# A new order and new batches for GpSimd's operand sums in a gated-MLP layer in split float32

## The chip, the cores and the metric

One NeuronCore of a Trainium2 chip. The metric is the device time of one execution in microseconds (us). Lower is better.

## The reference

One layer over x of 2048 tokens by 1024 features, float32: a chunked spatial-gating mixer, then a dense MLP, then a last RMSNorm.

```python
h = rmsnorm(x, norm_mix_g)
u, v = split(gelu(h @ a_w_in))              # a_w_in 1024 x 2048
v = rmsnorm(v, a_v_g)
s = einsum('gts,bnsgc->bntgc', tril(a_w_s), v) + a_b_s      # 128 x 128 per group
x = x + (u * s) @ a_w_out                   # 1024 x 1024
h = rmsnorm(x, norm_mlp_g)
a = relu(h @ mlp_w1)                        # 1024 x 4096
x = x + (a * a) @ mlp_w2                    # 4096 x 1024
return rmsnorm(x, final_g)
```

## The kernel before

Every large product is made of three matmuls of float32r parts, high by high, high by low and low by high (`PASSES`). ScalarE (ACT) rounds an operand to its high part, VectorE (DVE) subtracts it to get the low part, and TensorE (PE) multiplies. The last three products (`a_w_out`, `mlp_w1`, `mlp_w2`) also use a seven-product scheme in place of eight block products: the operands of a step are either blocks of the matrices or sums of blocks. Steps 2 to 5 of each seven (`S2, S1, S3, S4` on the activation side, `T2, T1, T3, T4` on the weight side) need such sums.

The tokens are four blocks of 512 (`q` = 0 to 3), two of them a pair. The order of PE is: block 0, block 1, output product of pair 0 (`out_pe`), block 2, block 3, output product of pair 1, then the up product (112 steps `g`, seven for each of `UP` = 16 units `u`; units 0 to 7 are token pair 0, units 8 to 15 pair 1), then the down product (56 steps). Each engine has its program written out by hand and runs it strictly in that order; semaphores join them.

GpSimd (POOL) has two kinds of work, in one program:

- **Jobs.** The list `jobs` (L294) has 44: four `wo`, sixteen `w1` (unit c of the weight `mlp_w1` needs its jobs 2c and 2c+1), four `x` for each token pair (`s_jobs[0]`, `s_jobs[1]`), sixteen `w2`. `add_up(n)` (L498) does one: wait until the job before is stored (there is one buffer, `job`), load 1 MB from device memory, four additions of 128x512, store 1 MB. `next_jobs(count)` does the next `count` of the list.
- **Row scales.** `rstd` (L489) turns four sums of squares into reciprocal roots, a pair of tiny operations for each of four tiles. `v_rstd` is needed by the gating, `x1_rstd` by `norm_x1` (L961) on DVE, which scales the rows of the attention result ahead of the transposes that feed the MLP.

POOL's program runs over q: some jobs, `rstd` of v, more jobs, and after an odd q the `rstd` of x1 for both blocks of the pair. Then it runs over the units u of the up product, some jobs at the start of each.

Who waits for these: `norm_x1` waits for `x1_rstd`, PE's `x1_transposes(q, half)` waits for `norm_x1` (semaphore `x1n_ready`, all four tiles). For blocks 0 and 1 the transposes lie inside block 2 (`first_v_end`, `second_v`), the first of them after 48 matmuls of block 2. For blocks 2 and 3 they lie ahead of steps g = 2 to 5 of the up product (L1428 to L1430). A job of kind `x` can only start when the transposed rows of its pair are stored (`x1T_stored`).

SyncE (SP) issues the loads. Of each pair's activation operands `up_operand(b, i)` (L318) loads one; for the sums it first waits for `job_stored` to reach the last `x` job of the pair, and everything behind it in SP's program waits as well. On DVE, `norm_x1(2)` stands ahead of the low parts that step g = 2 needs (`split_u(2)`, `split_x(0, 2)`):

```python
        for g in range(SECOND):
            c, i = g // STEPS, g % STEPS
            ahead(g)              # DVE: split_u(g + 2)
            ...
            renew(g)              # DVE: split_x(0, g + 2) for g < 5
```

Of the kernel before, what the change touches and what calls it, by code (L numbers as in the profile page):

```python
# [31 lines left out]
def build(nc: bass.Bass, x, xT, gains_T, final_g, a_w_in, a_w_s, a_b_s, a_w_out,  # L32
          mlp_w1, mlp_w2, out):
    _, L, D = x.shape
    F = mlp_w2.shape[1]
    G = a_w_s.shape[1]
# [127 lines left out]
    with ExitStack() as ctx:  # L164
# [94 lines left out]
        def step_done(g, j=None):  # L259

            j = width(g) - 1 if j is None else j
            return 4 * FIRST + (2 * g if g < SECOND else 4 * g - 2 * SECOND) + j + 1
# [27 lines left out]
        w1_jobs = [("w1", c, k) for c in range(2 * CHUNKS) for k in range(2)]  # L290
        w2_jobs = [("w2", c, k) for c in range(CHUNKS) for k in range(KU)]
        s_jobs = [[("x", b, k) for k in range(KU)] for b in range(PAIRS)]
        wo_jobs = [("wo", 0, k) for k in range(KU)]
        jobs = wo_jobs + w1_jobs[:8] + s_jobs[0] + w1_jobs[8:12] + s_jobs[1] + w1_jobs[12:] + w2_jobs  # L294

        def sums_stored(kind, index):
            return 16 * (max(n for n, job in enumerate(jobs) if job[:2] == (kind, index)) + 1)
# [8 lines left out]
        def x_squares(q):  # L306
            return q * TT

        def v_squares(q):
            return (BLOCKS + 4 * (q // 2) + q % 2) * TT  # L310

        def x1_squares(q):
            return v_squares(q) + 2 * TT
# [166 lines left out]
        def _(pool):  # L480
# [8 lines left out]
            def rstd(sq, before, ms, ms_done, r, r_done, n, tiles=TT, plus=eps):  # L489
                for t in range(tiles):  # L490
                    pool.wait_ge(squares, before + t + 1)
                    pool.tensor_tensor(ms[:, t:t + 1], sq[:, t:t + 1], plus[:, t:t + 1], ALU.add)\
                        .then_inc(ms_done, 1)
                    pool.wait_ge(ms_done, n * tiles + t + 1)
                    pool.tensor_tensor(r[:, t:t + 1], ms[:, t:t + 1], minus_half[:, t:t + 1], ALU.pow)\
                        .then_inc(r_done, 1)
# [51 lines left out]
            def next_jobs(count):  # L548
                nonlocal n
                for _ in range(count):  # L550
                    if n < len(jobs):
                        add_up(n)
                        n += 1

            for q in range(BLOCKS):
                next_jobs((1, 1, 1, 0)[q])
                rstd(v_sq, v_squares(q), v_ms, v_ms_done, v_rstd, v_rstd_done, q)
                if q == 0:
                    for later in range(1, BLOCKS):
                        cols = slice(later * TT, (later + 1) * TT)  # L560
                        rstd(x_sq[:, cols], x_squares(later), x_ms[:, cols], x_ms_done, x_rstd[:, cols],
                             x_rstd_done, later)
                next_jobs((2, 5, 3, 5)[q])
                if q % 2:
                    for h in range(2):
                        cols = slice(h * TT, (h + 1) * TT)
                        rstd(x1_sq[:, cols], x1_squares(q - 1 + h), x1_ms[:, cols], x1_ms_done, x1_rstd[:, cols],
                             x1_rstd_done, q - 1 + h)

            for u in range(UP):  # L570
                pool.wait_ge(products, step_done(u * STEPS))
                if not UP // PAIRS - 2 <= u <= UP // PAIRS:
                    next_jobs(2 if u < 4 or 9 <= u < 14 else 1)


            for half, cols, i in FIRST_PARTS:
# [916 lines left out]
```

## Time and profile before

| | |
|---|---|
| median of 3 runs | 1789.84 us (1789.38 to 1790.38) |
| the profiled execution | 1790.38 us, its span 1787.9 us |
| PE busy | 1775.5 us, 99% of the span |
| DVE, ACT, POOL busy | 64%, 44%, 26% |
| mean granted TensorE clock | 0.999 of full speed |
| bytes moved | 451.68 MB, 253 GB/s |

The span runs from the first to the last instruction. The time has 2.5 us more than the span. Busy shares of PE count matmuls that overlap, so a busy PE says only that it never stood without one.

### The profile page before, as it was taken

Reading aid. Unit: us, or ns where it says so; the run is one execution under the profiler, and the core shown is the slowest. Engines: PE = TensorE matmul, PEld = TensorE weight load, DVE = VectorE, ACT = ScalarE, POOL = GpSimd, SP = SyncE. Lnnn points to the kernel's source line nnn. Section 1 sums busy time; section 2 is a strip of 40 time slices with the busy share of each in tenths; the row PEclk is TensorE's granted clock in tenths of the full one; section 3 lists DMA queues with packets and bytes.
Section 4 is the critical chain, followed back from the end, with each engine's and each line's share of the span. In section 5 each row is a group of like instructions: output and inputs, shape, how many; then the busy total and the mean of one; then the engine's idle time right before and its main releaser. Section 6 shows DMA issues by size and latency. Waiting matters only on the chain.

```text
span 1787.9 us, 20071 instructions
## 1 busy us (share of the span) xinstructions
PE 1775.5 (99%) x8036; PEld 1475.2 (83%) x8036; DVE 1141.8 (64%) x1136; ACT 786.4 (44%) x862; POOL 462.9 (26%) x418
## 2 busy tenths in 40 slices
PE   9999999999999999999999999999999999999998
PEld 7888888888888888888788888888888888888886
DVE  3564994474886655664765665575766666866665
ACT  5925235535246544434644334454433335333332
POOL 2444442242334333330013333320242002000002
PEclk9999999999999999999999999999999999999999
DMA  9555668653679888887878888999877455755552
GB/s 362 226 193 176 253 225 298 230 178 118 242 251 366 288 298 283 278 265 240 306 254 276 276 283 293 328 396 340 298 266 277 188 189 212 261 194 199 204 198 97
DMA packets 135452, 451.68 MB, mean 253 GB/s; under 512 B 8128, under 2 KB 9152, under 8 KB 119616
## 3 DMA queue, kind: packets, MB, share of 16 engines
q1 hardware_dynamic: 101344, 323.77, 51.1%
q0 software_dynamic: 27344, 101.19, 16.0%
q10 hardware_dynamic: 6672, 25.44, 3.8%
q8 instruction: 63, 1.03, 0.2%
q14 instruction: 29, 0.24, 0.0%
HBM read 320.35 MB, written 130.02 MB: 252 GB/s over the span
## 4 chain that ended last, share of the span: by engine, by line
PE 97%; DVE 1%; ACT 1%; DMA 1%; issue 0%; ACTq 0%; DVEq 0%; POOLq 0%; POOL 0%
PE bank L1451 67%; PE bank L1261 14%; PE bank L1412 9%; PE bank L1250 5%; PE bank L1314 1%; PE bank L1283 1%; DMA hT_raw<-in_xT 1%; PE bank L1317 0%; DVE Y L1188 0%; ACT x_hi L620 0%; DVE Y L1159 0%; ACT hT_hi L698 0%; DVE w_lo L919 0%; DVE x_lo L936 0%; ACT w_hi L605 0%
## 5 line engine op out<-in xcount | busy, mean ns | idle before, releaser
L1451 PE MATMUL bank<-x_hi,u_hi 128*128 128x512 f32 x896 | 349.1, 390 | 1.6 <-DVE c L1159 1.6
L1451 PE MATMUL bank<-x_hi,u_lo 128*128 128x512 f32 x896 | 348.6, 389 | 0.0
L1451 PE MATMUL bank<-x_lo,u_hi 128*128 128x512 f32 x896 | 348.6, 389 | 0.0
L1451 PE MATMUL bank<-d_hi,a_hi 128*128 128x512 f32 x896 | 348.5, 389 | 0.0
L1451 PE MATMUL bank<-d_lo,a_hi 128*128 128x512 f32 x896 | 348.5, 389 | 0.0
L1451 PE MATMUL bank<-d_hi,a_lo 128*128 128x512 f32 x896 | 348.5, 389 | 0.0
L925 DVE TENSOR_TENSOR u_lo<-u_raw,u_hi 128x1024 fp32r<-128x1024 f32 x112 | 148.5, 1326 | 169.6 <-ACT u_hi L610 169.5
L1159 DVE TENSOR_TENSOR Y<-bank,Y 128x512 f32<-128x512 f32 x208 | 137.5, 686 | 174.1 <-PE bank L1451 174.0
L615 ACT ACTIVATE d_hi<-d_raw 128x2048 fp32r<-128x2048 f32 x56 | 107.5, 1919 | 296.9 <-DMA d_raw<-w2sum 162.0
L919 DVE TENSOR_TENSOR w_lo<-w_raw,w_hi 128x2048 fp32r<-128x2048 f32 x45 | 107.9, 2402 | 146.8 <-ACT w_hi L605 146.8
L1451 PEld LDWEIGHTS bank<-x_hi,u_hi 128*128 128x128 f32 x896 | 168.2, 188 | 36.9 <-DVE u_lo L925 2.3
L1451 PEld LDWEIGHTS bank<-d_lo,a_hi 128*128 128x128 f32 x896 | 168.2, 188 | 34.9
L1451 PEld LDWEIGHTS bank<-x_hi,u_lo 128*128 128x128 f32 x896 | 168.2, 188 | 34.9
L1451 PEld LDWEIGHTS bank<-d_hi,a_hi 128*128 128x128 f32 x896 | 168.2, 188 | 34.9
L1451 PEld LDWEIGHTS bank<-d_hi,a_lo 128*128 128x128 f32 x896 | 168.2, 188 | 34.9
L1451 PEld LDWEIGHTS bank<-x_lo,u_hi 128*128 128x128 f32 x896 | 168.2, 188 | 34.8
L610 ACT ACTIVATE u_hi<-u_raw 128x1024 fp32r<-128x1024 f32 x112 | 118.2, 1057 | 165.2 <-DMA u_raw<-in_mlp_w 105.3
L931 DVE TENSOR_TENSOR d_lo<-d_raw,d_hi 128x2048 fp32r<-128x2048 f32 x56 | 131.9, 2355 | 23.1 <-ACT d_hi L615 23.1
L523 POOL TENSOR_TENSOR job<-job 128x512 f32<-128x512 f32 x36 | 64.4, 1788 | 294.0 <-DMA job<-in_mlp_w 268.3
L942 DVE TENSOR_TENSOR a_lo<-a_raw,a_hi 128x2048 fp32r<-128x2048 f32 x56 | 131.9, 2354 | 8.6 <-ACT a_hi L624 8.6
L624 ACT ACTIVATE a_hi<-a_raw 128x2048 fp32r<-128x2048 f32 x56 | 107.4, 1918 | 55.8 <-DMA a_raw<-a2s 55.8
L842 ACT ACTIVATE c<-bank 128x512 f32<-128x512 f32 x96 | 56.9, 597 | 148.8 <-PE bank L1451 137.7
(125 smaller groups left out, 2793.3 us busy)
## 6 DMA issues: line engine op xcount, KB each, us to landing
a_raw<-a2s SPq DMA_DIRECT2D x56, 1024.0 KB, 7.4
a2s<-sums SPq DMA_DIRECT2D x32, 1280.0 KB, 9.5
job<-in_mlp_w POOLq DMA_DIRECT2D x32, 1024.0 KB, 9.3
u_raw<-w1sum SPq DMA_DIRECT2D x64, 512.0 KB, 5.1
d_raw<-w2sum SPq DMA_DIRECT2D x32, 1024.0 KB, 4.9
w_raw<-in_a_w_in SPq DMA_DIRECT2D x31, 1024.0 KB, 5.8
u_raw<-in_mlp_w SPq DMA_DIRECT2D x48, 512.0 KB, 5.4
d_raw<-in_mlp_w SPq DMA_DIRECT2D x24, 1024.0 KB, 5.1
```

The costliest lines, as they stand in the source:

```text
L610: act.activation(u_hi[g % SLOTS][:, :, :], u_raw[g % SLOTS][:, :, :], ACT.Copy)\
L615: act.activation(d_hi[d % SLOTS][:, :, :], d_raw[d % SLOTS][:, :, :], ACT.Copy)\
L624: act.activation(a_hi[d % SLOTS][:, :, :], a_raw[d % SLOTS][:, :, :], ACT.Copy)\
L919: dve.tensor_tensor(w_lo[s][:, :, :], w_raw[s][:, :, :], f32(w_hi[s][:, :, :]), ALU.subtract)\
L925: dve.tensor_tensor(u_lo[s][:, :, :], u_raw[s][:, :, :], f32(u_hi[s][:, :, :]), ALU.subtract)\
L931: dve.tensor_tensor(d_lo[s][:, :, :], d_raw[s][:, :, :], f32(d_hi[s][:, :, :]), ALU.subtract)\
L942: dve.tensor_tensor(a_lo[s][:, :, :], a_raw[s][:, :, :], f32(a_hi[s][:, :, :]), ALU.subtract)\
L1159: dve.tensor_tensor(rows, bank_of(g, j)[:, :], rows, ALU.add).then_inc(dve_read, 1)
L1250: ins = pe.matmul(banks[j][:, :], stationary(x_part, k, j), moving(y_part, k, j), start=False, stop=k == KU - 1 and n == 2)
L1261: ins = pe.matmul(banks[j][:, :], stationary(x_part, k, j), moving(y_part, k, j), start=first and k == 0 and n == 0, stop=final and k == K ...
L1412: ins = pe.matmul(out_bank(p, i)[j][:, :], stationary[x_part][:, k, j * P:(j + 1) * P], moving[y_part][:, k, :], start=i in (0, 1, 3) and ...
L1451: ins = pe.matmul(bank_of(g, j)[:, :], stationary[x_part][:, k, j * P:(j + 1) * P], moving[y_part][:, k, :], start=i in (0, 1, 3) and k == ...
```

## The change

The list of jobs gets another order, and the numbers of jobs at each place of POOL's program change. Job numbers by place, counted from 0:

| place in POOL's program | before | after |
|---|---|---|
| q = 0, ahead of and behind `rstd` of v | 0; 1, 2 | 0; 1, 2 |
| q = 1, the same | 3; 4 to 8 | 3; 4 to 9 |
| `x1_rstd` of blocks 0, 1 | | |
| q = 2 | 9; 10 to 12 | 10; 11, 12 |
| q = 3 | none; 13 to 17 | 13; 14 to 20 |
| `x1_rstd` of blocks 2, 3 | | |
| units 0 to 5 | 18 to 27 | 21 to 30 |
| units 9 to 15 | 28 to 39 | 31 to 39 |
| after that | 40 to 43 | 40 to 43 |
| the `x` jobs of pair 0, of pair 1 | 12 to 15; 20 to 23 | 16 to 19; 24 to 27 |
| the jobs for the second half of `w1` | 16 to 19, 24 to 27 | 12 to 15, 20 to 23 |

```diff
-        jobs = wo_jobs + w1_jobs[:8] + s_jobs[0] + w1_jobs[8:12] + s_jobs[1] + w1_jobs[12:] + w2_jobs
+        jobs = wo_jobs + w1_jobs[:12] + s_jobs[0] + w1_jobs[12:] + s_jobs[1] + w2_jobs
...
             for q in range(BLOCKS):
-                next_jobs((1, 1, 1, 0)[q])
+                next_jobs(1)
                 rstd(v_sq, v_squares(q), v_ms, v_ms_done, v_rstd, v_rstd_done, q)
...
-                next_jobs((2, 5, 3, 5)[q])
+                next_jobs((2, 6, 2, 7)[q])
                 if q % 2:
                     for h in range(2):
...
                 if not UP // PAIRS - 2 <= u <= UP // PAIRS:
-                    next_jobs(2 if u < 4 or 9 <= u < 14 else 1)
+                    next_jobs(2 if u in (0, 1, 2, 3, 10, 12) else 1)
```

No instruction is added or removed; each job's arithmetic and its bytes stay the same.

## Rows read from the trace of the kernel before

**Rows 1.** The page: engines over the span, granted clock in forty slices
```profile
span 1787.9 us, 20071 instructions
...
PE 1775.5 (99%) x8036; PEld 1475.2 (83%) x8036; DVE 1141.8 (64%) x1136; ACT 786.4 (44%) x862; POOL 462.9 (26%) x418
...
PEclk9999999999999999999999999999999999999999
```

**Rows 2.** Waits of PE: releaser, us in total, times, longest
```profile
PE bank L1420 <- POOL ident L483: 1.6, 1, 1.6
PE bank L1451 <- DVE c L1159: 1.6, 1, 1.6
PE bank L1261 <- DVE hT_lo L948: 1.2, 1, 1.2
PE bank L1261 <- DVE w_lo L919: 0.5, 1, 0.5
```

**Rows 3.** Chain that ended last, start of block 2: start, us, what
```profile
278.79 10.88 PE bank L1261 x48
289.67 1.75 PE bank L1283 x16
```

**Rows 4.** Timeline of POOL around `x1_rstd` of block 0: start, us, what [idle before]
```profile
248.93 0.78 POOL L505 DMA_DIRECT2D job<-in_mlp_w  x1 [4.46 <-DMA w1sum<-job]
260.05 1.56 POOL L523 TENSOR_TENSOR job<-job 128x512 f32<-128x512 f32 x1 [10.34 <-DMA job<-in_mlp_w]
...
266.99 0.74 POOL L539 DMA_DIRECT2D w1sum<-job  x1 [0.30 <-POOL job L529]
271.29 0.18 POOL L492 TENSOR_TENSOR x_ms<-x_sq,eps 128x1 f32<-128x1 f32 x1 [3.56 <-ACT junk L653]
```

**Rows 5.** DMA issues from 266 to 300 us: count, KB, median us to landing
```profile
w1sum<-job POOLq DMA_DIRECT2D x1, 1024.0 KB, 5.5
job<-in_mlp_w POOLq DMA_DIRECT2D x1, 1024.0 KB, 10.0
```

**Rows 6.** Timeline of POOL, jobs 13 to 17 and `x1_rstd` of block 2
```profile
426.51 0.18 POOL L492 TENSOR_TENSOR v_ms<-v_sq,eps 128x1 f32<-128x1 f32 x1 [28.53 <-ACT junk L653]
...
430.99 0.79 POOL L518 DMA_DIRECT2D job<-xs  x1
...
472.19 0.75 POOL L518 DMA_DIRECT2D job<-xs  x1 [4.13 <-DMA xs<-job]
...
501.43 0.77 POOL L505 DMA_DIRECT2D job<-in_mlp_w  x1 [12.68 <-issue]
...
523.38 0.77 POOL L505 DMA_DIRECT2D job<-in_mlp_w  x1 [4.13 <-DMA w1sum<-job]
...
539.49 0.74 POOL L539 DMA_DIRECT2D w1sum<-job  x1 [0.30 <-POOL job L529]
544.29 0.59 POOL L492 TENSOR_TENSOR x_ms<-x_sq,eps 128x1 f32<-128x1 f32 x1 [4.05 <-ACT junk L653]
...
548.20 0.55 POOL L495 TENSOR_TENSOR x_rstd<-x_ms,minus_half 128x1 f32<-128x1 f32 x1
```

**Rows 7.** Timeline of POOL, job 11
```profile
360.30 0.78 POOL L505 DMA_DIRECT2D job<-in_mlp_w  x1 [6.53 <-DMA w1sum<-job]
365.45 1.79 POOL L523 TENSOR_TENSOR job<-job 128x512 f32<-128x512 f32 x1 [4.38 <-DMA job<-in_mlp_w]
...
377.19 0.78 POOL L518 DMA_DIRECT2D job<-xs  x1 [4.15 <-DMA w1sum<-job]
```

**Rows 8.** Chain that ended last, start of the up product
```profile
552.78 10.88 PE bank L1451 x48
563.66 1.75 PE bank L1283 x16
565.41 5.47 PE bank L1451 x24
```

**Rows 9.** Timeline of DVE ahead of step g = 2
```profile
556.76 2.74 DVE L967 TENSOR_SCALAR x<-x,x_rstd 128x1024 f32<-128x1024 f32 x4
559.41 1.22 DVE L925 TENSOR_TENSOR u_lo<-u_raw,u_hi 128x1024 fp32r<-128x1024 f32 x1
560.70 2.29 DVE L936 TENSOR_TENSOR x_lo<-x_raw,x_hi 128x2048 fp32r<-128x2048 f32 x1
...
567.37 1.28 DVE L1159 TENSOR_TENSOR c<-bank,c 128x512 f32<-128x512 f32 x2
```

**Rows 10.** The tile `x_raw`: two lines of ACT, landing of all 14 loads
```profile
L620 ACT ACTIVATE x_hi<-x_raw x14: 1898/1906/1924, 530.3 to 881.4; 128x2048 fp32r<-128x2048 f32 x14
...
L324 ACTq DMA_DIRECT2D x_raw<-xs x7: 326/339/368, 832.0 to 870.5; - x7
...
DMA to landing us min/median/max: 6.4/8.6/14.6
```

**Rows 11.** The tile `job`: one addition (ns min/median/max), landing of all transfers
```profile
L525 POOL TENSOR_TENSOR job<-job x36: 1283/1297/3222, 39.1 to 1357.7; 128x512 f32<-128x512 f32 x36
...
DMA to landing us min/median/max: 4.6/7.2/21.2
```

**Rows 12.** PE's first 7 us in two stretches: busy (matmuls), clock, DMA
```profile
1.50:5.00 3.50, 3.41 (x16) 1.00 0.78 227
5.00:8.60 3.60, 3.56 (x30) 1.00 0.86 285
```

**Rows 13.** Timeline of POOL later: jobs 18, 23 and 27, units 9 and following
```profile
566.09 0.81 POOL L505 DMA_DIRECT2D job<-in_mlp_w  x1
...
681.24 0.75 POOL L518 DMA_DIRECT2D job<-xs  x1 [4.58 <-DMA xs<-job]
...
771.08 0.77 POOL L505 DMA_DIRECT2D job<-in_mlp_w  x1 [5.23 <-DMA w1sum<-job]
...
910.76 0.71 POOL L513 DMA_DIRECT2D job<-in_mlp_w  x1 [121.05 <-PE bank L1451]
...
1199.18 1.26 POOL L581 DMA_DIRECT2D Y<-x1s  x1 [6.03 <-DVE Y L1159]
```

## The prediction, made before the changed kernel was run

> **What bounds the kernel now.** I read the page first [rows 1]: PE is busy for 1775.5 of 1787.9 us and its clock stays at the top in every slice. Then PE's waits [rows 2]: only 4.9 us in all, of which 1.6 us (behind an addition on DVE) lies in the up product and the rest at the start. So there is next to nothing for a better order of jobs to win: at most that 1.6 us, 0.1%. And there is no slack on PE in which a new wait could vanish: each microsecond that PE stands goes straight into the time. The question is then only whether the new batches make something late. For that I read, for each place where other engines wait for POOL, when POOL is done and when PE needs it: the chain of work [rows 3, 8] for PE's side, the timelines of POOL and DVE [rows 4, 6, 7, 9] for the other.
>
> **The change part by part.** Work is only moved, so the sum is one of waits. A job has load, four additions, store, one after the other, and the next job starts when the store has landed.
>
> *Batch of q = 1, one job more (4 to 9) ahead of `x1_rstd` of block 0.* Before, the store of job 8 is issued at 266.99 and `x1_rstd` starts at 271.29, as soon as ACT has the squares [rows 4]. After, job 9 goes in between. The store lands 5.5 us after its issue [rows 5], so job 9 starts at 272.5. Its load took 10.0 us in that stretch [rows 5], job 11's took 5.2 from issue to first addition (360.30 to 365.45) [rows 7], job 8's 11.1 (248.93 to 260.05) [rows 4]; I take 9, near the first of these, whose stretch is the same. The four additions are 1.3 us each at the median [rows 11] and 6.9 together in job 8 (260.05 to 266.99) [rows 4]; I take 5.5, then 1.0 for the issue of the store. POOL is free at 288.0. Four tiles of `rstd` at 0.8 us each, with a slow first, are 3.9 us in all in [rows 6] (544.29 to 548.20, and the last 0.55); I take 3.4, then one tile of `norm_x1` at 0.7 (2.74 for four [rows 9]). All four tiles are scaled at 292.1. PE's transposes start at 289.67 [rows 3]. Stall A: 2.5 us. Bounds: with the 5.2 us load it is nothing (288.3 is before 289.67); with the 11.1 us load and additions of 6.9 it is 6. The scale of block 1 ends 3.2 us after and is not needed until its transposes, three quarters into the third unit of block 2, some 20 us later (a unit of 48 matmuls is 10.88 us [rows 3]): nothing.
>
> *Job 13 ahead of v's `rstd` in block 3.* Jobs 11, 12, 13 take the time in which 10, 11, 12 ran before, and POOL then stood idle for 28.5 us until 426.51, for ACT [rows 6]. Cost nothing; the cover is that idle time.
>
> *Batch of q = 3, seven jobs in place of five ahead of `x1_rstd` of block 2.* This is the main term. Before, five jobs start at 430.99, the fifth at 523.38, so four starts in 92.4 us, or 23.1 each; the fifth needs 16.8 us to the end of its store's issue at 540.23, and `x1_rstd` starts at 544.29 behind the squares [rows 6]. After, everything is 2.5 us later by stall A: job 14 at 433.5, job 18 (the fifth) at 525.9. Two more follow. Their distance is unknown; the shortest start to start is 16.9 us (360.30 to 377.19) [rows 7], the longest in this batch is 29.2 (472.19 to 501.43) [rows 6]. I take 20 for each, nearer the short one, because SP then holds back the five operand loads that stood beside job 17 (below): job 20 starts at 565.9. It needs the 16.8 us of [rows 6], plus 1.3 because the held loads now run beside it: POOL is free at 584.0. `rstd` 3.4, last tile of `norm_x1` 0.7: transposes can start at 588.1. On DVE `split_u(2)` (1.2) and `split_x(0, 2)` (2.3) stand behind `norm_x1(2)` [rows 9], so step g = 2 can start at 591.6. Before, it starts at 565.41 [rows 8], and with stall A at 567.9. Stall B: 23.7 us. Bounds, all by rows: two starts at 16.9 us and the last job at 16.8 give 430.99 + 92.4 + 33.8 + 16.8 + 7.6 = 581.6, a stall of 16; two at 29.2 and a last job of 19.0 (load 11.1, additions 6.9, issue 1.0, as in [rows 4]) give 608, a stall of 43.
>
> *The sums of pair 0, jobs 16 to 19 in place of 12 to 15.* SP waits for them before it loads the operand of step 2, and the loads of steps 3, 4, 5 and 6 and of later weights stand behind it. Job 19 is stored at about 566, the load of `S2` lands 8.6 us later (14.6 at the worst), ACT needs 1.9 [rows 10], DVE 2.3: ready at 579, or 585. That is before 588.1, so it lies under stall B and costs nothing. Without that cover it alone would be a stall of 11 to 17.
>
> *The clock.* PE stands for over 20 us, which it never does before, so no row shows a fall. The start shows the price of coming back [rows 12]: the first 16 small matmuls took 3.41 us, the next 30 took 3.56, so half the pace (1.2 GHz in place of 2.4, though the row's clock column says 1.00) for some 3.5 us, a loss of 1.7. Part of it falls on the 16 transposes, while PE waits for DVE anyway. I take 1.0, between 0 and 1.7. The Trainium skill (TensorE: Matmul & The Clock Gate, "What's actually happening") says that an idle array falls back to half rate and must be busy again before it is released; the trace agrees at the kernel's start.
>
> *The units.* Jobs 21 to 30 run in units 0 to 5. Before, the ten of these units started 22.8 us apart (566.09 to 771.08 for nine steps [rows 13]); now they start at 592 and the last at 797. Of the sums that are read from here on only the `x` jobs of pair 1 come later: their last started at 681.24 [rows 13] and would now be started at 730, and stored by 750, with the first load of pair 1's operands at 832.0 [rows 10]. The second half of the `w1` sums comes earlier in the list than before, and the first three `w2` jobs now run in units 3 to 5. From unit 9 POOL has nine jobs in place of twelve; before, it kept up all the same, as it waited for DVE at 1199.18 for its next task [rows 13]. All this costs and gives nothing; the cover is 80 us and more at each place.
>
> Sum: 2.5 + 23.7 + 1.0 = 27.2 us on the profiled 1790.38, which makes 1817.6. The profiled execution is 0.5 us above the median of the runs, so I say 1817.
>
> **The rivals.**
>
> 1. *Not slower: quick transfers.* If the jobs run at their shortest, the batch of seven ends in time. The rate decides: POOL must be free at 560.3 (567.9 less 7.6 for `rstd`, norm and splits), so 433.5 + 6p + 16.8 = 560.3 and p = 18.3 us per job on the mean. For it: job 11 took 16.9 [rows 7], transfers landed in 4.6 us at best [rows 11], and the held loads leave room. Against: the median landing is 7.2 and the first four distances of this very batch have a mean of 23.1 with the same traffic beside them. Were it so, the time would be 1790. A chance of 3%. The Trainium skill (DMA: Bandwidth & Descriptors, "Anatomy of one DMA") gives 2.0 us plus the bytes over 436 GB/s for a GpSimd transfer, 4.4 us for 1 MB; a job would then take some 15 us and there would be no stall B. The trace shows 4.6 at the best and 7.2 in the middle, so I don't follow it.
>
> 2. *The operand loads are late as well.* Five loads of 1 MB, a store of x1 of 2 MB and job 20's load all start at about 566. If `S1` and `S3` land late, steps 3 and 4 wait too, and DVE, with u, x, sums and `norm_x1(3)` to do in a row, is late behind them. The steps with transposes are 7.2 us apart (1.75 and 5.47 [rows 8]) and DVE needs 3.5 to 7.5 us for each (1.22, 2.29, where there are any 1.28 and 2.74 [rows 9]), so a second wait is at most 5 or so: 1822. Chance 9%.
>
> 3. *Damage downstream.* The jobs of units 0 to 5 run back to back to 813 and meet the weight loads, for which PE has only two steps (11 us by [rows 8]) in hand. Each late load would cost 1 to 3 us; five of them make 1828. Against: before, the same ten jobs in the same units cost PE nothing. Chance 5%.
>
> 4. *Faster.* The 1.6 us of the up product vanishes and no stall comes. Needs rival 1 as well: under 1%.
>
> **How the numbers follow.** The two stalls as worked out, 82%; rivals 9, 5, 3 and under 1%. The prediction is the first: 1817. Its range: stall A from 0 to 6, stall B from 16 to 43 but most of it between 16 and 33 since both late jobs at the longest distance is unlikely, clock 0 to 1.7. Low: 1789.8 + 0 + 16 = 1806. High: 1789.8 + 6 + 33 + 1.7 = 1831, which takes in rivals 2 and 3. A measurement of this kernel tells from no change what is over 0.2%, 3.6 us. Slower by more than that: 96%; within: 3%; faster: 1%.
>
> **What would show it.** In the changed kernel PE has a wait of about 24 us at g = 2 behind DVE (`x` L967 or `x_lo` L936) near 564 to 592, and one of 0 to 6 us at 290. POOL's last job of the batch is stored at about 584, and `x_rstd` follows at once, without a wait for ACT. SP has one long wait for the stored sums ahead of `x_raw`. After 592 PE's pattern is the old one, moved by a constant. The prediction is wrong if jobs 18 to 20 come under 18.3 us apart on the mean of the batch, or if a second wait of PE appears beyond 600.

## The result and the profile after

The changed kernel takes 1834.63 us (median of 4 runs, 1833.72 to 1838.58) against 1790.11 us: a ratio of 1.0251, with an interval of 1.0233 to 1.0269. That is 44.5 us slower, where 27 were forecast (1817, range 1806 to 1831). The direction and both places are right. The size is not: the time lies 3.6 us above the top of the range.

The page of the changed kernel, to set beside [rows 1], has the same instructions in a longer span. Three of its forty slices have less of PE, the seventh (8) and the thirteenth and fourteenth (4 and 7), and the last two of them a lower clock:

```profile
span 1831.7 us, 20071 instructions
...
PE 1780.8 (97%) x8036; PEld 1479.1 (81%) x8036; DVE 1153.2 (63%) x1136; ACT 787.6 (43%) x862; POOL 460.1 (25%) x418
...
PE   9999998999994799999999999999999999999998
...
PEclk9999999999997899999999999999999999999999
```

PE's waits (releaser, us in total, times, longest), beside [rows 2]: a new line comes first, and the 1.6 us of the up product are 1.1.

```profile
PE bank L1283 <- DVE x L967: 39.3, 2, 32.7
...
PE bank L1451 <- DVE c L1159: 1.1, 1, 1.1
```

L1283 are the transposes, L967 is `norm_x1`. The chain that ended last shows who was behind DVE, at each of the two waits. The first, in block 2 (beside [rows 3] and [rows 4]; pieces of waiting for issue are left out):

```profile
272.48 11.51 DMA job<-in_mlp_w
...
289.76 0.75 POOL w1sum L539
...
291.61 1.03 POOL x_rstd L495
...
294.07 0.97 POOL x_rstd L495
...
295.06 0.76 DVE x L967
...
295.96 3.65 PE bank L1283 x16
299.61 8.34 PE bank L1261 x36
307.95 1.75 PE bank L1283 x16
```

Job 9 stands ahead of the row scale as forecast, the 16 transposes start at 295.96 in place of 289.67, and they take 3.65 us in place of 1.75. PE's next transposes come at 307.95 in place of 299.60 (that one is from the same chain before): stall A is 8.35 us.

The second, ahead of g = 2, on POOL's timeline, beside [rows 6]: the start of the batch, then its fifth, sixth and seventh job and the scale behind them. The 17.01 before the addition are POOL's wait for the seventh load.

```profile
439.38 0.81 POOL L505 DMA_DIRECT2D job<-in_mlp_w  x1
...
531.20 0.75 POOL L518 DMA_DIRECT2D job<-xs  x1 [4.13 <-DMA xs<-job]
...
553.54 0.75 POOL L518 DMA_DIRECT2D job<-xs  x1 [4.19 <-DMA xs<-job]
...
575.65 0.75 POOL L505 DMA_DIRECT2D job<-in_mlp_w  x1 [4.13 <-DMA xs<-job]
...
593.40 1.26 POOL L523 TENSOR_TENSOR job<-job 128x512 f32<-128x512 f32 x1 [17.01 <-DMA job<-in_mlp_w]
...
599.68 0.26 POOL L492 TENSOR_TENSOR x_ms<-x_sq,eps 128x1 f32<-128x1 f32 x1
```

And on the chain, beside [rows 8]:

```profile
604.27 0.77 DVE x L967
...
605.08 3.68 PE bank L1283 x16
608.75 6.36 PE bank L1451 x24
615.11 1.75 PE bank L1283 x16
```

Step g = 2 starts at 608.75 in place of 565.41, 43.3 us late; with the slow step itself it is 44.2 us (615.11 against 570.88), and the span ends 43.8 us later. So 8.35 us are lost at the first place, 35.9 at the second, and 0.4 come back later. No other wait of PE is longer than 1.6 us.

The clock is the part that no row before could show. Stretches of the changed kernel: us, PE busy (matmuls), granted clock, DMA share, GB/s.

```profile
289.50:296.00 6.50, 0.04 (x1) 0.77 0.85 260
296.00:299.60 3.60, 3.60 (x17) 0.50 0.38 155
...
580.00:600.00 20.00, 0.00 (x0) 0.50 1.00 404
605.00:608.60 3.60, 3.52 (x17) 0.50 0.00 0
```

The granted clock fell while PE stood: 0.77 on the mean of the first wait, 0.50 in a stretch of the second. In the 16 transposes after each it is 0.50, that is 1.2 GHz, and they ran at half the pace.

### The profile page after: what moved, and what is told of

It reads as the page before. It is cut to its first block, busy times and chain, and to the rows that moved or that the text cites. A ratio compares the mean times of both kernels' runs of the same rounds, so it can differ in the third digit from the quotient of the medians.

```text
span 1831.7 us, 20071 instructions
## 1 busy us (share of the span) xinstructions
PE 1780.8 (97%) x8036; PEld 1479.1 (81%) x8036; DVE 1153.2 (63%) x1136; ACT 787.6 (43%) x862; POOL 460.1 (25%) x418
## 3 DMA queue, kind: packets, MB, share of 16 engines
q8 instruction: 63, 1.03, 0.2%
## 4 chain that ended last, share of the span: by engine, by line
PE 80%; DMA 11%; POOL 6%; issue 1%; DVE 1%; ACT 1%; ACTq 0%; DVEq 0%; POOLq 0%
PE bank L1451 65%; PE bank L1261 11%; DMA job<-in_mlp_w 4%; PE bank L1250 2%; DMA w1sum<-job 2%; DMA job<-xs 2%; DMA xs<-job 1%; POOL job L523 1%; POOL job L529 1%; PE bank L1283 1%; POOL job L527 1%; POOL job L525 1%; DMA hT_raw<-in_xT 1%; PE bank L1314 1%; ACT junk L653 0%
```

## The experiments

Each time is a median of 4 runs with its own runs of the kernel before beside it (1790.3, 1789.9 or 1790.5 us), but for one, as said.

**One part alone: six jobs in the first batch.** The kernel before, old list:

```diff
-                next_jobs((2, 5, 3, 5)[q])
+                next_jobs((2, 6, 2, 5)[q])
```

> The kernel before with one edit: six jobs in place of five ahead of x1_rstd of blocks 0 and 1, the old list. Theory 1 (POOL does its program in order, so x1_rstd is late behind job 9 and PE waits at the first transposes of block 2): the changed kernel's stall there, alone, that is 6.3 us idle and about 2 us of half clock, so 1798 to 1799. Theory 2 (the new order of the list, with its late x sums, makes the loss): 1790, no wait of PE at 290.

1799.16 us, ratio 1.0060 (1.0036 to 1.0084). PE waited once, for 6.8 us, behind the same line. Stall A comes by itself, with no change in the order of the list: theory 1. It costs 8.9 us by the medians and 9.1 by the chain (PE's second transposes of block 2 at 308.74 in place of 299.60).

**The other part alone, in two doses.** The kernel before, old list, six and then seven jobs in the last batch:

```diff
-                next_jobs((2, 5, 3, 5)[q])
+                next_jobs((2, 5, 3, 6)[q])     # and (2, 5, 3, 7)
```

> The kernel before with six jobs in place of five ahead of x1_rstd of blocks 2 and 3, the old list. Theory 1: POOL is free at about 563 in place of 540, x1_rstd ends at 567.5, the transposes start some 5 us late and the clock may fall: 1795 to 1798. Theory 2: 1790, since the x sums are stored as early as before.

> The kernel before with seven jobs in place of five ahead of x1_rstd of blocks 2 and 3, the old list, so the operand loads are not held back and do not stand beside the last job. Theory 1: the seventh job ends at about 582, transposes at 587.5 in place of 563.7, plus 3 us of half clock: 27 us, so 1817; its last job takes 13 to 14 us and not the 23 of the changed kernel. Theory 2: 1790 to 1797.

Six: 1801.62 us, ratio 1.0064 (1.0049 to 1.0079). Seven: 1820.32 us, ratio 1.0168 (1.0152 to 1.0183). The old list pays for the batch as the new one does, so a longer batch is enough for a loss. Six cost 3.6 us more than the top of my expectation, seven 3.3 us more. The chains of the two kernels say why, first of the one with six:

```profile
546.27 15.33 DMA job<-in_mlp_w
```

and of the one with seven:

```profile
544.90 15.41 DMA job<-in_mlp_w
...
574.26 4.98 DMA job<-in_mlp_w
...
590.19 0.77 DVE x L967
...
591.00 3.64 PE bank L1283 x16
594.64 5.47 PE bank L1451 x24
```

The sixth job's load of 1 MB takes 15 us. Beside it stand the last two of SP's five operand loads, a weight and ACT's 2 MB store of x1; in the kernel with six jobs 6.5 MB are moved in its 16 us (546 to 562). The seventh takes 5 us, when PE stands and nothing else is moved. What was expected, less additions of 5.5 and an issue of 1.0, leaves some 10 us for the first (POOL free at 563, job started at 546.27) and 6.5 to 7.5 for the second (a last job of 13 to 14).

The new list can't be run with the old batches: job 19 would stand behind the `rstd` of block 3, which needs squares that ACT makes behind `split_x(0, 2)`, which needs the load of `S2`, which needs job 19. So the order of the list puts job 19, the sixth of the last batch, ahead of the scale of block 3. That follows from the code and was not run.

**The changed kernel with one job less in the last batch.**

```diff
-                next_jobs((2, 6, 2, 7)[q])
+                next_jobs((2, 6, 2, 6)[q])
```

> The changed kernel with six jobs (14 to 19) in place of seven ahead of x1_rstd of blocks 2 and 3. Theory 1: x1_rstd comes at 572 to 576 and no longer decides; SP's load of S2 behind the stored job 19 (575.4) does, ready at about 584.6 against a start of 574: stall A of 8.4 and a stall B of 12 to 13, so 1811. If the late sums cost nothing under any cover: 1798 to 1802.

1822.01 us, ratio 1.0178 (1.0161 to 1.0195). 11 us above my expectation. PE's waits in this kernel are three and not two:

```profile
PE bank L1283 <- DVE x L967: 11.0, 2, 6.5
PE bank L1283 <- ACT x L710: 7.3, 1, 7.3
PE bank L1451 <- issue: 4.1, 1, 4.1
```

The 7.3 us behind ACT's copy of transposed rows was in no theory. The next two experiments show where it comes from.

**The row scales ahead of the last jobs.** The changed kernel, all jobs in the same list, each scale as soon as its squares are there:

```diff
-                next_jobs((2, 6, 2, 7)[q])
+                next_jobs((2, 5, 2, 5)[q])
                 if q % 2:
                     for h in range(2):
                         cols = slice(h * TT, (h + 1) * TT)
                         rstd(x1_sq[:, cols], x1_squares(q - 1 + h), x1_ms[:, cols], x1_ms_done, x1_rstd[:, cols],
                              x1_rstd_done, q - 1 + h)
+                        next_jobs(((0, 1), (1, 1))[q // 2][h])
```

> The changed kernel with its list, but the row scales of x1 moved ahead of the last jobs: after an odd q five jobs, the scales of the pair's first block, then (q = 3) one job, the scales of the second block, one job; for q = 1 both scales and then the sixth job. Theory: stall A vanishes, the transposes ahead of g = 2 are on time, and only the load of S2 behind job 19 is late, by 10 to 12 us plus 2 of clock: 1801 to 1804. Rival (the sums are not late by themselves): 1790.

1815.22 us, ratio 1.0141 (1.0124 to 1.0158): 19.4 us of the loss go, stall A with them, and the late sums keep 25.3, twice what I expected. The waits of PE, one line of ACT's timeline, and the chain (lines are one further down here):

```profile
PE bank L1452 <- issue: 11.6, 1, 11.6
PE bank L1284 <- ACT x L711: 8.2, 1, 8.2
```

```profile
573.14 1.91 ACT L621 ACTIVATE x_hi<-x_raw 128x2048 fp32r<-128x2048 f32 x1 [14.02 <-DMA x_raw<-xs]
```

```profile
563.64 4.65 DMA xs<-job
568.30 0.32 SPq L324
...
570.90 23.39 DMA u_raw<-w1sum
594.31 1.06 ACT u_hi L611
...
598.14 2.32 ACT x L711 x4
600.59 3.65 PE bank L1284 x16
```

The first wait is the operand of g = 2, `S2`: SP can issue its load only when job 19 is stored (568.28), and ACT stood 14.0 us for it. The second is a weight of only 0.5 MB. SP issues it at 570.90, right behind the five operand loads that the last job set free, and it lands 23.4 us later; ACT stands in `split_u(4)` for it, and behind that in ACT's program is the copy of transposed rows for which PE waits. The issues between 568 and 600 us (count, KB, median us to landing) show the burst, 11.5 MB in 32 us:

```profile
x_raw<-xs SPq DMA_DIRECT2D x5, 1024.0 KB, 12.7
x1s<-x ACTq DMA_DIRECT2D x1, 2048.0 KB, 12.7
u_raw<-w1sum SPq DMA_DIRECT2D x2, 512.0 KB, 18.2
```

In the kernel before, SP issued the same five operand loads over 21.3 us, from 532.75 on, as their buffers came free.

**That weight ahead of the burst.** The same kernel, SP's order alone changed:

```diff
             up_weight(2)
             up_weight(3)
+            for g in range(2):
+                sp.wait_ge(products, step_done(g))
+                up_weight(g + SLOTS)
             up_operand(sp, 0, 2)
...
-                if g + SLOTS < SECOND:
+                if 1 < g < SECOND - SLOTS:
```

> The kernel of scales_first, but SP loads the weights of steps 4 and 5 ahead of its wait for the x sums, so that these 0.5 MB loads don't stand behind five of 1 MB. Theory 5 (the first wait, 11.6 us, is S2 itself; the second, 8.2 us at g = 3 plus half clock, is ACT standing in its split_u(4), whose weight lands after 23 us behind the burst): the second wait goes, the time falls from 1815 to 1803 to 1807. Rival (the burst's bytes are late as a whole, whatever their order): 1811 or more, with the wait moved to another step.

1806.54 us, ratio 1.0089 (1.0074 to 1.0104). The second wait is gone, one stays, at g = 2 (again a wait of PE):

```profile
PE bank L1455 <- issue: 13.6, 1, 13.6
```

So of the 25.3 us that late sums cost, 9 were the queue order behind them, and 16 the operand `S2` with the clock it costs: 13.6 us of wait, and 2.3 because the step behind it took 7.82 us in place of 5.47.

**SP held until job 20 is stored.** The changed kernel, and one wait more ahead of `up_operand(sp, 0, 2)`:

```diff
+            sp.wait_ge(job_stored, 16 * 21)
             up_operand(sp, 0, 2)
```

> The changed kernel with SP's loads from S2 on held back until job 20 is stored, not job 19. Theory 6 (the last job took 23 us and not 17 because its load of 1 MB, 17.7 us, ran beside the five operand loads that job 19 set free): job 20's load lands in 5 to 6 us, x1_rstd comes 12 us earlier, and the operand S2, now last, decides: step g = 2 at 600 to 604 in place of 608.75, but later weights are late as in scales_first, so 1828 to 1845. Rival: job 20's load takes 15 us and more all the same.

1838.65 us, ratio 1.0270 (1.0255 to 1.0285). SP's operand loads in the changed kernel, which are held here:

```profile
575.37 2.63 SPq L324 DMA_DIRECT2D x_raw<-xs  x5
```

And with the edit, the job's load, PE's transposes ahead of g = 2, and later the weight's load (the second line is of the timeline, the others are of the chain):

```profile
576.22 4.94 DMA job<-in_mlp_w
```

```profile
592.90 3.67 PE L1284 MATMUL bank<-ident,x 128*128 128x128 f32 x16 [19.99 <-DVE x L968]
```

```profile
593.98 23.32 DMA u_raw<-w1sum
...
623.60 3.65 PE bank L1284 x16
```

Theory 6 holds in part. With nothing beside it job 20's load takes 4.9 us and not 17.7, the transposes start 12.2 us earlier (592.90 and not 605.08), and step g = 2 at 600.57, as expected. But SP's loads are not all that moved: ACT's 2 MB store of x1 stands in its program behind the split of `S2` and went from 580.36 to 596.24 with them, so the run does not part the two. The burst then comes later, uncovered, and costs more than that gives.

**PE kept busy while it waits.** The changed kernel with transposes of the identity in the two waits, 50 in the first, 260 and then 300 in the second:

```diff
                     if q == 2 and k == 0:
+                        pe.wait_ge(x1_attn, out_added(0, 6))
+                        for _ in range(50):
+                            pe.transpose(bank_set(2, 1)[3][:, 0:P], ident[:, :], ident[:, :])
                         x1_transposes(0, 0, bank_set(2, 1))
...
+                if g == 2:
+                    pe.wait_ge(x1_attn, out_added(1, 6))
+                    for _ in range(260):
+                        pe.transpose(BANK[1][3][:, 0:P], ident[:, :], ident[:, :])
```

> The changed kernel with idle time of PE filled: 50 transposes of the identity ahead of the first transposes of block 2 and 260 ahead of those at g = 2, into a bank that the real transposes then overwrite. They should end before the wait does. Theory 3 (4.9 us of the loss are matmuls at the half clock after each wait: 1.9 and 0.2 at the first, 1.9 and 0.9 at the second): 1829.5 to 1831, and the 16 transposes take 1.75 us in both places. Rival (they are slow for another reason, such as DVE's writes of the same rows): 1834.6 and 3.7 us as before.

> As warm, with 300 in place of 260 transposes of the identity ahead of g = 2, since 260 ended 5 us early and the clock fell again. Theory 3: the real 16 transposes take 1.75 us in both places, and 3 to 4 us come off the changed kernel: 1830 to 1832. Rival: the time stays at 1834 to 1836, because something else takes back what the clock gives.

1835.52 us and 1834.31 us, ratios 1.0257 and 1.0254, the changed kernel's own within their intervals. With 260 they ended 5.1 us before the wait did, and the real ones took 3.67 us again. With 300 the granted clock stayed at the top in every slice of the page, and the transposes took 1.97 us in both places. From the chain, first at block 2, then at g = 2:

```profile
296.17 0.76 DVE x L967
...
604.76 0.77 DVE x L967
...
605.57 1.97 PE bank L1283 x16
...
608.95 5.71 PE bank L1458 x24
614.66 1.75 PE bank L1283 x16
```

Half of theory 3 holds: the slow transposes are the clock's. The other half falls: 3 to 4 us did not come off. At g = 2 PE has to wait for DVE's splits of `u` and `x` behind `norm_x1` anyway, so it starts at 608.95 with a fast clock and at 608.75 with a slow one. At the first place the transposes start 1.0 us later than in the changed kernel (296.98) and end 0.8 earlier at the next ones (307.16 against 307.95); job 20's load then took 18.6 us and not 17.7.

What the clock costs is read from the last scaled tile to PE's next transposes. At the first place that is 12.9 us in the changed kernel (295.06 to 307.95) and 11.0 here (296.17 to 307.16), at the second 10.8 (604.27 to 615.11) and 9.9 (604.76 to 614.66): 1.9 and 0.9 us. The time of the whole kernel does not show them, as the scales came 1.1 and 0.5 us later here, and what was won at the first place went into job 20's load, 1.0 us longer.

**The tiny operations.** The changed kernel, `norm_x1` waits for all four scales first (one run with a profile):

```diff
-                    dve.wait_ge(x1_rstd_done, q * TT + t + 1)
+                    dve.wait_ge(x1_rstd_done, q * TT + TT)
```

> The changed kernel, but norm_x1 on DVE waits for all four tiles of x1_rstd ahead of its first, so that POOL's tiny operations don't stand beside DVE's. Theory 4 (they are slowed from 0.55 to 0.96 us by DVE's passes): POOL's pow operations take 0.55 us for the awaited block, POOL needs 3.2 us for four tiles in place of 4.6, and DVE's 2.7 us come behind: the time within 1 us of the changed kernel. Rival: they stay at 0.96 us.

1836.16 us. On the chain the pow operations (the second of each pair) of block 0 took 0.56, 0.55, 0.55 and 0.56 us, where the changed kernel has 0.56, 1.03, 0.96 and 0.97: theory 4. DVE's pass of 0.75 us over a 128x1024 tile nearly doubles POOL's pow on one column that runs beside it. It gives nothing here, since DVE's work comes behind instead.

## Why the prediction was wrong

- **No gain to be had, no slack to hide in.** Right. PE's old wait in the up product went from 1.6 to 1.1 us, and the loss stands in two waits of PE and the slow clock behind them.
- **Job 13 ahead of v's scale, units 0 to 5 and 9 to 15.** Right: no wait of PE appears there; POOL stood idle for 34.5 us ahead of v's scale. Rival 3 did not come, nor did rivals 1 and 4.
- **Stall A, 2.5 us forecast, 8.35 measured.** The mechanism is right, three terms were small. Job 9 started at 272.48 as forecast (272.5), but its load took 11.6 us and not 9: a little over the bound of 11.1, and not the value that I took. Four scales took 4.6 us and not 3.4, because DVE's `norm_x1` runs beside them. And the clock fell, 1.9 us on the transposes, where the prediction had a price of the clock for the long wait alone. The bounds said 0 to 6, so this stall alone was outside. The wait by itself is 6.3.
- **Stall B, 23.7 us forecast, 35 measured without the clock.** Again the mechanism is right. The first four starts took 91.8 us (92.4 forecast). Then: the two late distances 22.3 and 22.1 us and not 20 each (4.5 us); job 20, 24.1 us and not 18.1 (6.0 us); the scales 1.2 us. With the 5.9 us by which stall A came out larger, less the 0.6 of the first starts, these are 17.0 us of the 17.15 between 591.6 and 608.75. The bounds by rows, 16 to 43, hold the 35. The range did not: it stopped at 33, on the view that two late jobs at the longest distance are unlikely. The distances were not the longest; the stall passed 33 by adding several terms that were all small.
- **The step that failed** is the size of a job beside the traffic of its place, most of all in the last job of the batch: "plus 1.3 because the held loads now run beside it". The allowance that was needed over job 17's 16.8 us is 7.3. The same step failed with job 9's load, taken at 9 us (11.6), and with the two late distances, taken at 20 "because SP then holds back the five operand loads" (22.3 and 22.1). Job 17's load took 10.3 us beside SP loads issued over 21.3 us. Job 20's took 17.7 beside five issued in 2.6 us, two weights and the 2 MB store of x1. The burst is not all of it. With the old list and the loads spread out, the sixth job's load beside the same store already took 15.3 us, 5.0 more than job 17's; the burst adds 2.4 to that. It is not DVE's passes either: DVE stood for 34.1 us until 600.69. How the rest divides between loads and store was not tested; with neither beside it, it takes 4.9.
- **The sums, "without that cover it alone would be a stall of 11 to 17".** The wait alone costs 16.1 us (1806.54 against 1790.48). But only with the weights moved; as the code stands it is 25.3, since the loads held behind the operands are late as well and ACT waits for one of them. The prediction named the weights that stand behind the operands and gave them no price. Rival 2 looked for a second wait at DVE; it exists, but at ACT, and shows only where stall B does not cover it.
- **The clock, 1.0 us forecast.** Close at g = 2, where 0.9 us fell on the step and the rest on time in which PE waited for DVE; missing at stall A. The Trainium skill (TensorE: Matmul & The Clock Gate, "HAM oscillation") tells of a kernel whose waits for loads each bring the slow clock back; the rows agree for waits of 6.3 and 32.7 us, each followed by a granted clock of 0.50.
- **The page's transfer time.** The Trainium skill's fit for a GpSimd transfer (DMA: Bandwidth & Descriptors, "Anatomy of one DMA — SWDGE (gpsimd) path"), an estimate of 4.4 us for 1 MB, is close to the 4.9 and 5.0 us of a load that runs alone, and far from the 11.6 and 17.7 us on the path here. The prediction was right not to follow it, and should have taken the next step: ask what runs beside the load.

The parts add up. Stall A alone is 8.9 us, seven jobs in the old list 30.0, together 38.9; the changed kernel has 44.5. Most of the 5.6 us between, 5.1, is the batch itself, 160.3 us from its first load's issue to the free POOL in place of 155.2 us with seven jobs in the old list. That is far less than the 12.7 us between the two last loads (17.7 and 5.0), because in the old list the sixth job pays for the traffic: its load took 15.4 us and its store 8.0, against 9.1 and 4.6 in the changed kernel. The other 0.5 us was not traced.

## What to carry to other kernels

An engine that runs a hand-written program is a queue: before jobs are added ahead of a small result, find who waits for it, when, and at what pace the jobs go on the mean, for the bound of one job times the batch. A wait in a load queue is paid twice, once by the load that waits and again by the loads behind it, which come out as one burst and land late (0.5 MB took 23.4 us here); give the small and early ones a place ahead of the wait. In a kernel with 99% of PE busy an order of work that looks only at totals can lose 2.5% by two waits.

## What the runs showed of the hardware

A 1 MB load from GpSimd's queue took 4.9 to 5.0 us with nothing beside it, 15.3 to 15.4 us beside spread operand loads and a 2 MB store, and 17.7 us beside the burst and a 2 MB store. A 0.5 MB load issued right behind the five operand loads of a burst landed after 23.4 us. PE's granted clock was at half in the transposes behind a wait of 6.3 us. POOL's pow on 128x1 took 0.96 to 1.03 us beside a DVE pass over 128x1024 of float32, 0.55 us without.
